# A decoder layer on eight cores: projection sums dealt out differently over a head's blocks, and the first query slab loaded in pieces

**Trace summary.** The page is one execution under the profiler, slowest core; times in us unless marked ns, Lnnn a source line. Parts: engine busy times, 40 slices in busy tenths (PEclk is TensorE's granted clock), DMA queues, the critical chain, the costliest instruction groups (busy, mean ns, idle before and its releaser), DMA issues.

```text
span 3096.5 us, 44639 instructions; the slowest of 8 cores (3090.4 to 3096.5 us)
## 1 busy us (share of the span) xinstructions
PE 2974.9 (96%) x15180; PEld 1426.7 (46%) x15180; DVE 1343.6 (43%) x1806; ACT 984.9 (32%) x1887; POOL 939.0 (30%) x1302
## 2 busy tenths in 40 slices
PE   1899999999999999999999999999999999999998
PEld 1444444545454444444444444444444444444443
DVE  1331878787878787886000323232100112121333
ACT  2641545444444545453213533333211000000111
POOL 0002747566463728363100000000000122222343
PEclk9899999999999999999999999999999999999999
DMA  9893656555555545456424243242799664457862
GB/s 241 275 260 50 79 92 95 89 89 75 74 78 72 79 72 77 77 82 112 77 31 52 35 63 59 43 68 55 138 185 156 156 105 79 89 106 144 199 225 113
DMA packets 458716, 328.58 MB, mean 106 GB/s; under 512 B 191872, under 2 KB 422656, under 8 KB 452096
## 3 DMA queue, kind: packets, MB, share of 16 engines
q0 software_dynamic: 185184, 109.10, 30.2%
q1 hardware_dynamic: 261504, 205.62, 25.0%
q10 hardware_dynamic: 11808, 11.02, 1.2%
HBM read 331.99 MB, written 58.72 MB: 126 GB/s over the span
## 4 chain that ended last, share of the span: by engine, by line
PE 91%; DMA 4%; DVE 2%; issue 1%; ACT 1%; SPq 1%; POOL 0%; ACTq 0%; DVEq 0%; POOLq 0%
PE psall L811 18%; PE psall L954 14%; PE psall L808 14%; PE psall L1011 13%; PE psall L1024 7%; PE psall L987 7%; PE psall L915 7%; PE psall L871 4%; PE psall L883 4%; DMA wps<-w_ada 2%; DVE Sb L1423 1%; DMA wpt<-w_ada 1%; DMA sg<-sgT 1%; PE psall L786 0%; ACT wbf L1058 0%
## 5 line engine op out<-in xcount | busy, mean ns | idle before, releaser
L811 PE MATMUL psall<-hT,ring 128*128 128x512 bf16 x2944 | 703.2, 379 | 11.9 <-DVE hT L1334 8.6
L808 PE MATMUL psall<-ring,hT 128*128 128x512 bf16 x2048 | 484.2, 379 | 0.4
L954 PE MATMUL psall<-hT,ring 128*128 128x512 bf16 x2048 | 447.2, 379 | 0.0
L811 PEld LDWEIGHTS psall<-hT,ring 128*128 128x128 bf16 x2944 | 282.3, 98 | 335.5 <-issue 17.8
L1423 DVE SCALAR_TENSOR_TENSOR Sb<-dist,psall 128x1024 f32<-128x1024 f32 (+7 forms) x384 | 339.4, 904 | 191.5 <-PE psall L871 186.4
L1197 ACT ACTIVATE Sb<-Sb,nm 128x128 bf16<-128x128 f32 (+15 forms) x256 | 308.7, 1207 | 233.3 <-DVE nm L1427 232.6
L1427 DVE TENSOR_REDUCE nm<-Sb 128x1 f32<-128x128 f32 (+15 forms) x256 | 329.2, 1286 | 26.8 <-DVE Sb L1423 0.5
L954 PEld LDWEIGHTS psall<-hT,ring 128*128 128x128 bf16 x2048 | 199.1, 98 | 234.3
L808 PEld LDWEIGHTS psall<-ring,hT 128*128 128x128 bf16 x2048 | 197.8, 98 | 219.5 <-issue 0.5
L871 PE MATMUL psall<-kT,qT 128*128 128x512 bf16 (+3 forms) x640 | 222.0, 347 | 24.2 <-DVE Sb L1423 21.7
L1011 PE MATMUL psall<-yb,ring 128*128 128x512 bf16 x1024 | 231.5, 379 | 1.9 <-DMA yb<-ybT 1.9
(11 more groups left out here) (131 smaller groups left out, 3015.6 us busy)
## 6 DMA issues: line engine op xcount, KB each, us to landing
ring<-w_in POOLq DMA_DIRECT2D x224, 128.0 KB, 4.2
ring<-w_in POOLq DMA_DIRECT2D x20, 1024.0 KB, 21.6
ring<-w_in POOLq DMA_DIRECT2D x9, 2048.0 KB, 22.9
xt<-x SPq DMA_DIRECT2D x16, 1024.0 KB, 10.6
wps<-w_ada SPq DMA_DIRECT2D x16, 1024.0 KB, 20.3
wpt<-w_ada SPq DMA_DIRECT2D x16, 1024.0 KB, 9.9
sg<-sgT SPq DMA_DIRECT2D x64, 256.0 KB, 5.0
xo<-x SPq DMA_DIRECT2D x16, 1024.0 KB, 6.6
```

Source lines behind the costliest of these rows:

```text
L808: ins = pe.matmul(bank(n), lhsT=hT[:, tb, k, r * 128:(r + 1) * 128], rhs=sl[:, k, :], start=(k == 0), stop=(k == DC - 1))
L811: ins = pe.matmul(bank(n), lhsT=sl[:, k, off:off + 128], rhs=hT[:, gr[3], k, :], start=(k == 0), stop=(k == DC - 1))
L954: ins = pe.matmul(p_, lhsT=slab[n % 2][:, k, off:off + 128], rhs=hT[:, 2 * hf + q % 2, k, :], start=(k == 0), stop=(k == DC - 1))
```

**Timings so far.**

| | before |
|---|---|
| median of 3 runs | 3102.42 us (3101.18 to 3318.4) |
| the profiled execution | 3098.32 us |
| its span on the slowest core | 3096.5 us (cores 3090.4 to 3096.5) |
| TensorE matmul busy | 2974.9 us (96%) |
| VectorE busy | 1343.6 us (43%) |
| ScalarE busy | 984.9 us (32%) |
| GpSimd busy | 939.0 us (30%) |
| granted TensorE clock, cores | 0.991 to 0.993 |
| copies into the ring issued between 190 and 245 us, issue to landing | 22.6 least, 29.3 median, 37.3 us longest |
| TensorE's wait for VectorE, 1236 to 1262 us (12th to 14th block of the seventh head) | 2.3 us in 3 waits |

**Reference program.**

```python
mod = silu(c) @ w_ada + b_ada                     # (2048,) @ (2048, 6144)
shift, scale, gate = split(mod, 3)
h = rmsnorm(x) * norm_gain * (1 + scale) + shift  # (2048, 2048)
a_u, a_v, a_z, b_q, b_k, b_v, b_z, g_a, g_b = split(h @ w_in, 9)   # w_in (2048, 18432)
# branch A: chunked gMLP on gelu(a_u), gelu(a_v), a_z
# branch B: 8 heads, two causal softmax maps with ALiBi each:
#   w = softmax(q0 k0) - lam * softmax(q1 k1); o = w @ v; rmsnorm(o) * silu(b_z)
m = sigmoid(g_a) * (y_a @ w_branch_a) + sigmoid(g_b) * (y_b @ w_branch_b)
y = rmsnorm(x + gate * (m @ w_out))
```

**Modification.** Of a head's 32 projection sums, the second block gets one instead of two and the 13th three instead of two. The shift pieces 16 and 17 go to two buffers of the scale pieces and are loaded ahead of input tiles 8 to 15; all shift pieces are multiplied two sums earlier, beside sums 13 to 28 instead of 15 to 30, with their casts moved accordingly. The first query slab is loaded in eight copies of four chunks by 256 columns (a quarter being two of them) with a semaphore for each quarter, and sums 32 to 35 are done together, chunk by chunk, instead of one after the other.

```diff
--- before.py
+++ after.py
@@ -176,8 +176,8 @@
     UNITS = [(0, 0), (1, 0), (0, 1), (1, 1), (0, 2), (0, 3), (1, 2), (1, 3)]
     NPRE = 48
     PBANK = (0, 1, 5, 6)
-    PER_STEP = (2, 2, 1, 1, 1, 2, 2, 2, 2, 2, 2, 2, 2, 3, 3, 3)
-    ADA_AT = {n: 1 for n in range(15, 31)}
+    PER_STEP = (2, 1, 1, 1, 1, 2, 2, 2, 2, 2, 2, 2, 3, 3, 3, 3)
+    ADA_AT = {n: 1 for n in range(13, 29)}
     HK = 4
 
     groups = [("K", 2 * a + q // 2, q % 2, tb) for a, tb in UNITS for q in range(4)]
@@ -262,7 +262,7 @@
     landed = []
     total = [0, 0]
     for n, (kind, i) in enumerate(jobs):
-        parts = 8 if 4 <= n < 2 * H + 4 else 0 if n == 0 else 1
+        parts = 8 if 4 <= n < 2 * H + 4 else 0 if n in (0, 2) else 1
         total[n % 2] += parts * (32 if kind in ("QG", "KQ", "VZ", "A", "M") else 16)
         landed.append(total[n % 2])
     assert jnum[("WO", 0)] % 2 == 0
@@ -277,6 +277,7 @@
 
         s_ring = [sem("ring%d_landed" % i) for i in range(2)]
         s_k01 = [sem("k01_%d_landed" % i) for i in range(4)]
+        s_q0 = [sem("q0_%d_landed" % i) for i in range(4)]
         s_c1 = sem("first_consts_landed")
         s_c2 = sem("attn_consts_landed")
         s_dist = sem("dist_landed")
@@ -436,7 +437,7 @@
             return w_ada[kg * 512:(kg + 1) * 512, c0:c0 + 512].rearrange("(k p) n -> p k n", p=128)
 
         def wpiece(P):
-            return wps[P % 4] if P < 16 else wpt[P % 4]
+            return wps[P % 4] if P < 16 else wps[P % 4 + 2] if P < 18 else wpt[(P + 2) % 4]
 
         def mbank(u, f_):
             return (2 * (u % 4) + f_ + 1) % 8
@@ -457,10 +458,12 @@
                     sp.dma_start(out=xt[tt % 4][:], in_=x[tt * 128:(tt + 1) * 128, :]).then_inc(s_xt[tt % 4], 16)
 
                 def load_ada(P):
-                    if 16 <= P < 20:
-                        sp.wait_ge(s_xs, P - 3)
+                    if P in (16, 17):
+                        sp.wait_ge(s_cd if P % 2 == 0 else s_ca, 8)
                     elif P >= 4:
                         sp.wait_ge(s_cd if P % 2 == 0 else s_ca, (P - 4) // 2 + 1)
+                    if 18 <= P < 22:
+                        sp.wait_ge(s_xs, P - 5)
                     sp.dma_start(out=wpiece(P)[:], in_=wada(P)).then_inc(s_wp[P % 4], 16)
 
                 for tt in range(4):
@@ -473,9 +476,11 @@
                 sp.dma_start(out=G2h[:], in_=sublng.partition_broadcast(128)).then_inc(s_c2, 16)
                 sp.dma_start(out=lng_s[:], in_=lngT).then_inc(s_c2, 16)
                 sp.dma_start(out=lnb_s[:], in_=lnbT).then_inc(s_c2, 16)
+                load_ada(16)
+                load_ada(17)
                 for tt in range(8, NT):
                     load_x(tt)
-                for P in range(16, 32):
+                for P in range(18, 32):
                     load_ada(P)
                 sp.dma_start(out=dist[:], in_=c_dist).then_inc(s_dist, 16)
 
@@ -643,7 +648,11 @@
                         pool.tensor_scalar(out=dst, in0=gft[m % 2][:], scalar1=0.5, scalar2=0.5,
                                            op0=ALU.mult, op1=ALU.add).then_inc(s_gfd, 1)
 
-                load_slab(pool, 2)
+                pool.wait_ge(*spent[0])
+                for q in range(4):
+                    k = slice(4 * q, 4 * q + 4)
+                    pool.dma_start(out=slab[0][:, k, 0:256], in_=wsrc(w_in, 3 * D, 256)[:, k, :]).then_inc(s_q0[q], 16)
+                    pool.dma_start(out=slab[0][:, k, 256:512], in_=wsrc(w_in, 7 * D, 256)[:, k, :]).then_inc(s_q0[q], 16)
                 load_slab(pool, 3)
                 pool.wait_ge(s_lam, 5)
                 for n in range(32, NPRE):
@@ -797,7 +806,7 @@
                     else:
                         pe.wait_ge(s_ev, n - 1)
                     j, off = job_of(gr)
-                    if j:
+                    if j not in (0, 2):
                         pe.wait_ge(s_ring[j % 2], landed[j])
                     if 32 <= n < NPRE and n % 4 == 0:
                         pe.wait_ge(s_fix, DC * ((n - 32) // 4 + 1))
@@ -853,7 +862,15 @@
                     for _a in range(ADA_AT.get(n, 0)):
                         ada(nP)
                         nP += 1
-                for n in range(32, NPRE):
+                for k in range(DC):
+                    if k % 4 == 0:
+                        pe.wait_ge(s_q0[k // 4], 32)
+                        pe.wait_ge(s_fix, k + 4)
+                    for n in range(32, 36):
+                        if k == 0:
+                            pe.wait_ge(s_ev, n - 3)
+                        k_tile(n, k)
+                for n in range(36, NPRE):
                     for _m in project(n):
                         pass
 
@@ -1148,6 +1165,8 @@
                         square(10)
                     if k == 7:
                         square(11)
+                    if k == 13:
+                        cast(17)
                 act.wait_ge(s_lam, 2)
                 act.activation(out=ld[:, 2:4], in_=ld[:, 0:2], func=AF.Exp).then_inc(s_lexp, 1)
                 evac(8)
@@ -1169,20 +1188,19 @@
                 evac(13)
                 h_odd(2 * DC + 15)
                 evac(14)
+                cast(19)
                 evac(15)
                 for n in range(16, 20):
                     h_odd(4 * n - 16 + 1)
-                    if n == 16:
-                        cast(17)
-                    elif n == 17:
-                        cast(19)
+                    if n == 17:
+                        cast(21)
                     elif n == 19:
-                        cast(21)
+                        cast(23)
                     h_odd(4 * n - 16 + 3)
                     evac(n)
                 for n in range(20, 32):
-                    if n % 2 and n < 30:
-                        cast(n + 2)
+                    if n % 2 and n < 28:
+                        cast(n + 4)
                     evac(n)
                 for n in range(32, NPRE):
                     evac(n)
@@ -1349,6 +1367,8 @@
                     h_even(DC + k)
                     if k % 4 == 2 and k < 12:
                         scale_x(9 + k // 4)
+                    if k == 12:
+                        cast(16)
                 dve.wait_ge(s_c2, 4 * 16)
                 for i in range(2):
                     if i:
@@ -1375,7 +1395,7 @@
                 h_even(2 * DC + 10)
                 scale_x(15)
                 h_even(2 * DC + 12)
-                cast(16)
+                cast(18)
                 h_even(2 * DC + 14)
 
                 def shift_quarter(j):
@@ -1392,11 +1412,12 @@
 
                 for k in range(0, DC, 2):
                     h_even(3 * DC + k)
-                    if k == 2:
-                        cast(18)
+                    if k == 4:
+                        shift_quarter(0)
                     if k == 12:
-                        shift_quarter(0)
-                for j in range(1, 4):
+                        cast(22)
+                shift_quarter(1)
+                for j in range(2, 4):
                     cast(18 + 4 * j)
                     shift_quarter(j)
                 for k in range(DC):
```

**After the run.** Change in run time: -0.23%.

| | before | after |
|---|---|---|
| median of all 22 runs | 3105.62 us | 3098.14 us |
| profiled execution | 3098.32 us | 3099.42 us |
| its span, slowest core | 3096.5 us | 3097.5 us (cores 3085.0 to 3097.5) |
| first score matmul, by core (median) | 291.6 to 295.5 us (294.4) | 294.1 to 299.4 us (297.4) |
| from the first to the last score matmul (median) | 1147.1 to 1147.8 us (1147.7) | 1138.6 to 1140.1 us (1138.9) |

The ratio of after to before is 0.9977 (95% interval 0.9969 to 0.9984): 0.23% faster, some 7 us of 3102.

The account below looks back on a forecast made before the run. TensorE, busy 96% of the span, was taken to bound both places, so only its waits could be won: 3102.4 - 8 (start) - 12 (heads) = 3082 us, with 3073 to 3096 us in 8 cases of 10.

Parts of the forecast that it names:

- the 8.6 us wait before the first query sum: Start, TensorE idle 228.7 to 237.3 us: the query slab's landing ends it, and loading in pieces wins 8 us.
- leaving the queues sooner: Start: shift pieces, two sums earlier, also leave the queues sooner; no separate gain beside the 8 us counted there.
- a slower outcome: GpSimd pacing value groups by one or two us a head, early shift pieces holding back input tiles: about 3108 us.
- the heads gain 12 us: Score matmuls: one more sum, about 3.5 us of TensorE work, covers a 1.6 us wait at each 13th block's end.
- the sum taken from the second block: A head's start: costs nothing, since VectorE is busy only 54.9 of 71 us before the 12th block.
- GpSimd as the next limit at a head's start: Value groups: GpSimd, busy 62.4 of 71 us, might pace them by one or two us a head; part of 3108 us.

**Why the prediction was wrong.**

The forecast was 3082 us, 20 us under before, of which 8 were to come from the query slab at the start and 12 from the heads; the kernel took 3098 us, some 7 us less than before.

**The main cause.** The gain stayed at some 7 us because two of the 1 MB shift pieces were put ahead of input tile 8 in SyncE's queue, and the DMA engines were full. Tile 8 took 20.3 us to land instead of 7.9 on the slowest core (over all cores and traces 15.5 to 23.1 us with the two copies in front, 7.5 to 11.6 without), TensorE idled 9.65 us before the second token block's key sums and then ran at a granted clock of 0.55 for a few microseconds. With these two copies behind input tile 11 and nothing else altered, tile 8 took 11.3 us, attention began at 285.4 us instead of 297.4, and the kernel took 3081.2 us against 3097.8 before on the same chip. Leaving the part on the shift pieces out altogether gave 3081.0 us, where the changed kernel took 3090.0 on that chip.

**That the query slab, and not the shift, ended the 8.6 us wait before the first query sum:** right. The profile named VectorE, but the 16 shifts needed were done before the sum could begin. (The landing at 237 us does not follow from the first issue at 197.9 us plus 37.3; the slower half was issued at 199.8 us, which gives 237.1.) With the slab in pieces alone the wait was gone and attention began 9.6 us earlier, somewhat more than the 8 us counted. That is also more than the waits of 5.8 to 8.8 us themselves, by less than two traces of one kernel differ (294.7 and 297.4 us).

**That the shift pieces' part helps by leaving the queues sooner:** this step failed. The two early pieces were taken as a gain at the late end, and their price at the early end, where they hold back the input tiles, was named only for a slower outcome and stood in the sum at nothing, where 9 to 12 us were due. The gain at the late end did not come either: with the pieces behind tile 11 and the shift sums still two places earlier, attention began at 285.4 us, and without this part at 285.3 us. All that was needed was in the trace before: a DMA share of 0.94 to 1.01 from 104 to 137 us, and tile 8's copy in that stretch with TensorE at work on what it feeds. With this part alone attention started when it did before (294.4 us), because its delay hid behind the slab's wait.

**That the heads gain 12 us, by one more projection sum beside the 13th block:** the mechanism was right, the size too large. The 1.6 us wait at the end of a head's 13th block did go in all eight heads, 12.8 us together (8 times 1.6, which the forecast put at 12). But the sum taken from the second block was counted as free, and it was not: TensorE now reaches the long blocks sooner, and waits at the 10th to 12th blocks grew from 2.6 to 6.7 us over the heads. With the new sums per block alone the stretch of the heads went from 1147.7 to 1138.8 us, 8.9 us.

**The parts added up:** 9.6 us from the slab and 8.9 from the heads, less 9.4 to 12.1 for tile 8 (starts of 294.7 and 297.4 us in the two traces of the changed kernel, against 285.3 without the shift part; some 2 us of the larger start were there before tile 8 was issued), is 6 to 9 us gained, and 0.9977 of 3102 us is 7. The forecast of 3082 us was in effect that of the kernel without the early shift pieces, which took 3081.0 us. That the two are so near is partly luck: the slab's gain was counted 1.6 us too low and that of the heads 3.1 us too high.

**GpSimd as the next limit at a head's start:** did not come. GpSimd's busy time in 71 us of the seventh head was 62.7 us against 62.4, and on one core TensorE's waits for VectorE's scores fell by 8.7 us (21.7 to 13.0) where its heads became 9.0 us shorter (1147.7 to 1138.7), which leaves no new wait for GpSimd.

**What to carry to other kernels.**

Before moving a copy forward in a queue, list what it overtakes and ask whether the DMA engines have room in that stretch: with a share near 1, what stands in front delays the next tile by its transfer at least (here 2 MB, an estimated 7 to 9 us, cost it about 11 us), and the wait appears at the consumer of the overtaken tile, far from the part that was changed. Two waits in a row hide one another: a part that alone changed nothing (1.0002) cost 9 to 12 us once the wait behind it had been removed, so measure each part also on top of the others. And when work is moved from one step to another of a pipeline that two engines share in turn, count what happens where it was taken away too: the time that it filled there can be what kept a later step from waiting.

**What the runs showed of the hardware.**

A busy share of the DMA engines near 1 does not say that bytes move. Two 1 MB copies more in the queue took tile 8 from a median of 8.2 us to landing over the eight cores before to one of 19.7 us in the changed kernel (18.4 and 19.1 us in the two other traces with the pieces in front). At the 240 to 320 GB/s of that stretch 2 MB are an estimated 7 to 9 us. In the changed kernel's first trace the DMA view from 113 to 118.5 us, in the middle of it, has

```profile
DMA packets 492, 0.47 MB, mean 86 GB/s; under 512 B 230, under 2 KB 322, under 8 KB 489
...
q1 hardware_dynamic: 492, 0.47, 91.1%
```

so 86 GB/s with the engines 91% busy on SyncE's queue. A dip lies between 110 and 118 us on the slowest core of every kernel, before included, but its depth differs: over these 8 us it moved 164 GB/s in this trace, 256 GB/s in the kernel before, and 256 GB/s in the changed kernel's second trace. There tile 8 took 19.6 us all the same, so a dip as deep as the first trace's is not needed to hold it back.

By their landing, what moves in the dip is in part four small copies of constants, which SyncE issues from 93.8 to 96.2 us ahead of the two pieces: they landed at 114.6 to 120.9 us, and 230 of the 492 packets are under 512 B. But the same copies landed at 113.4 to 115.2 us in the kernel before, and there 289 GB/s moved from 112 to 115 us with 323 packets under 512 B. So small packets alone do not make the dip so deep; what does stays open, as does what tile 8 lost beyond the transfer of the two pieces.
